# Turning B, K and V in the RWKV scan: the first head of each pair in the array's transposing mode

## The chip, the cores and the metric

The kernel runs on all eight NeuronCores of one Trainium2 chip, as one program with different inputs for each core. The metric is the device time in microseconds of the slowest core. TensorE is called PE here (PEld is its loading of weights), VectorE DVE, ScalarE ACT, GpSimd POOL and SyncE SP. A "pass" is one matrix instruction record on PE; a float32 product of this kernel shows two of them.

## What is computed

One step of a small diffusion backbone: a layer with a retention branch and an RWKV-7 branch, merged, followed by a retrieval of experts (PEER). The change lies in the RWKV-7 branch, whose recurrence is, for each head and token:

```
def step(S, xt):
    r_t, w_t, k_t, v_t, kk_t, a_t = xt
    sk = jnp.einsum('bhvk,bhk->bhv', S, kk_t)
    S = (S * w_t[:, :, None, :] - sk[..., None] * (kk_t * a_t)[:, :, None, :]
         + v_t[..., None] * k_t[:, :, None, :])
    y = jnp.einsum('bhvk,bhk->bhv', S, r_t)
    return S, y
```

There are 8 heads of 64 channels, 1024 latent and 256 context tokens, two directions. All data are float32.

## The kernel before

Each core has 192 tokens of its own (three chunks of 64) and, for the states that reach them, 14 slots of foreign chunks. The function `rwkv` runs the recurrence by chunks. The eight heads lie as four pairs: the first head of a pair on partitions 0 to 63 (`LANES[0]`), the second on 64 to 127 (`LANES[1]`). A unit is one pair of one chunk, and a group is eight units: seven foreign groups (two chunks each), then three own groups (one chunk, both directions).

Of each group the scan needs products with the decayed keys and values, the inverse of a triangular 64 by 64 matrix per unit and head, and B, K and V with tokens and channels exchanged. The work is written out as a list of steps, in the same order for every engine, with semaphores between them:

- `prepare`, job `BA` and `KA` (L1396, own groups L1403): products of B and K with A, masked by DVE (L1605, L1609) into `gb` and `gk`. Job `low` (L1387): one 128 by 128 product for the inversion of the 8 by 8 blocks, which waits for DVE's `compact` (L1619 to L1627) and feeds DVE's `solve` (L1639, L1643).
- `prepare`, jobs `TV`, `TB`, `TK` (L1388 to L1392), the turnings: per unit and head a product of the 64 by 64 operand, held as weights, with the identity `ident`, which leaves its transpose in a bank of PSUM; ACT copies the bank to `vn`, `bn` or `kn` (L1501). The first head's result goes to partitions 0 to 63 of the bank, the second's to 64 to 127. A turning has 8 pairs of products; `TV` of an own group has 4, as both directions share V. The last product of a job raises `prep_s`.
- `invert` (L1417, L1431): three levels of two products each with ACT (L1512) and DVE (L1668 to L1674) between them; the first L1417 of a group waits for DVE's transposition at L1658.
- `carry`: the state taken on by one chunk (parts X at L1453 and L1454, U at L1462, S at L1469 and L1470; Y, L1480 to L1482, for own chunks).

During the inversion of a group the next group is prepared: in the six gaps of the inversion stand BA; compact and KA; TV and low; two solve rows and TB; the other solve rows and TK; nothing. Parts of two carries of the group before stand behind them. PE works strictly in the order of this list, so a longer turning moves everything behind it on PE. The operations before (`own_operands`) and after (`group_norms`, `merge`, `peer`) are blocks of their own with a barrier between them.

Three other places use the transposing mode already: L708 in the retention stage (96 by 128), L2084 and L2119 in the PEER stage (128 by 86).

Of the kernel before, what the change touches and what calls it, by code (L numbers as in the profile page):

```python
# [69 lines left out]
LANES = [slice(0, HD), slice(HD, P)]  # L70
# [1178 lines left out]
def rwkv(nc, constants, fx, fv, fg, ox, ov, og, yT, state_out, states_stored):  # L1249
# [56 lines left out]
    with ExitStack() as ctx:  # L1306
        sb, pb, sem = opener(nc, ctx)
        own_row, own_block, blocks, mar, lev, first, keep, cap, none, init, ident = constants.values()
# [26 lines left out]
        def operand(g, e, j, q):  # L1335

            kind, at, _ = groups[g]
            if kind == "foreign":
                at = slice((at + j // PAIRS) * CH, (at + j // PAIRS + 1) * CH)
                return fv[LANES[e], j % PAIRS, at] if q == 3 else fx[LANES[e], j % PAIRS, (FA, FB, FK)[q], at]  # L1340
            at, (r, p) = slice(at * CH, (at + 1) * CH), divmod(j, PAIRS)
            if q == 3:
                return ov[LANES[e], p, at]
            return ox[LANES[e], p, r, QA:QR + 1, at] if q == 4 else ox[LANES[e], p, r, (QA, QB, QK, None, None, QR)[q], at]
# [21 lines left out]
        with nc.Block() as block:  # L1366
# [8 lines left out]
            def _(pe):  # L1375
                MM = nc.tensor.matmul

                def prepared(g, job):
                    kind, _, units = groups[g]
                    n = number[g, job]  # L1380
                    out = prep[n % PREP]
                    if n >= PREP:
                        pe.wait_ge(read_s[n % PREP], n // PREP)
                    if job == "low":

                        pe.wait_ge(compact_s, g + 1)
                        mm = MM(out[:, 0:units], blocks[:], spread[:, 0:units].rearrange("p j t s -> p j (t s)"), start=True, stop=True)  # L1387
                    elif job in BY_ACT:  # L1388
                        for j in range(PAIRS if kind == "own" and job == "TV" else units):
                            for e in range(2):  # L1390
                                mm = MM(out[LANES[e], j, :], operand(g, e, j, {"B": 1, "K": 2, "V": 3}[job[1]]),
                                        ident[LANES[e], LANES[e]], start=True, stop=True)  # L1392
                    elif kind == "foreign":
                        for j in range(units):
                            for e in range(2):
                                mm = MM(out[LANES[e], j, :], operand(g, e, j, {"B": 1, "K": 2}[job[0]]), operand(g, e, j, 0),  # L1396
                                        start=True, stop=True)
                    else:
                        pairs = out[:].rearrange("p (j q) t -> p j q t", q=2)
                        for p in range(PAIRS):  # L1400
                            j = int(job[2]) * PAIRS + p
                            for e in range(2):
                                mm = MM(pairs[LANES[e], p], operand(g, e, j, {"B": 1, "K": 2}[job[0]]), operand(g, e, j, 4),  # L1403
                                        start=True, stop=True)
                    mm.then_inc(prep_s, 1)
# [79 lines left out]
                for step in steps:  # L1485
                    if step[0] in ("prepare", "invert", "carry"):
                        {"prepare": prepared, "invert": inverted, "carry": carry}[step[0]](*step[1:])
# [1137 lines left out]
```

## Time and profile before

| | us |
|---|---|
| median of 3 runs | 1519.83 (1513.93 to 1520.92) |
| the profiled execution | 1515.88 |
| its span on the slowest core (core 1) | 1513.8 |
| the spans of all cores | 1479.5 to 1513.8 |
| PE busy in the span | 1290.3 (85%), 10616 records |
| DVE, POOL, ACT busy | 871.3, 512.0, 283.5 |
| the scan | from 548.5 to about 775, its turnings from 552 to 736 |

A busy PE is a row of overlapping records: in a stream of products each record lasts longer than the distance to the next start, so the cost of a pass is read from the distance of starts in the timeline, not from its duration. "Idle before" is counted from the end of the last record. The granted clock is a share of 2.4 GHz; its lower level is 0.50, 1.2 GHz.

### The profile page before, as it was taken

The page shows a single profiled execution, that of the slowest core. Times are in us where ns is not written, and L with a number is a line of the kernel's source. Part 1 is how long each engine was busy: PE and PEld are TensorE (multiplying, and loading weights), DVE is VectorE, ACT ScalarE, POOL GpSimd, SP SyncE. Part 2 cuts the span into 40 slices and gives each one's busy share as a digit, 9 for nine tenths or more (in the row PEclk, how much of TensorE's full clock was granted, in tenths as well). Part 3 has the DMA queues.
Part 4 walks back from the last instruction along what each step waited for, and adds up shares of the span by engine and source line. Part 5 has one row for each costly group of instructions (what it writes and reads, how often), then busy time and mean ns, then how long its engine had stood idle before and what let it go on. Part 6 is the DMA issues. An engine that isn't in the chain of part 4 may idle for free. (4 is left out here: it accounts for less than half of the span.)

```text
span 1513.8 us, 25885 instructions; the slowest of 8 cores (1479.5 to 1513.8 us)
## 1 busy us (share of the span) xinstructions
PE 1290.3 (85%) x10616; PEld 898.5 (59%) x10616; DVE 871.3 (58%) x1883; ACT 283.5 (19%) x543; POOL 512.0 (34%) x520
## 2 busy tenths in 40 slices
PE   6579999998778437888868897999998989899995
PEld 4579999996678327888758786343332323333331
DVE  2576621555688986777634156474746575666441
ACT  4210121122486432222120321020000010000000
POOL 1400000000000623776210013556565656566551
PEclk8589999996798669999987777799999999999998
DMA  9625311120443000000035258999999999999993
GB/s 293 216 101 199 148 66 32 53 77 21 164 161 122 21 0 3 4 4 3 3 99 161 84 160 282 296 321 313 321 315 317 315 326 300 309 323 313 320 322 105
DMA packets 74484, 264.82 MB, mean 175 GB/s; under 512 B 12212, under 2 KB 14836, under 8 KB 70400
## 3 DMA queue, kind: packets, MB, share of 16 engines
q0 software_dynamic: 52832, 200.83, 40.9%
q1 hardware_dynamic: 20528, 62.05, 12.4%
q8 instruction: 84, 1.38, 0.4%
q10 hardware_dynamic: 1008, 0.30, 0.1%
q14 instruction: 32, 0.26, 0.1%
HBM read 261.92 MB, written 1.23 MB: 174 GB/s over the span
## 5 line engine op out<-in xcount | busy, mean ns | idle before, releaser
L2326 DVE SCALAR_TENSOR_TENSOR pe_p<-pe_u,pe_xb 128x1024 f32<-128x1024 f32 (+1 forms) x176 | 214.7, 1221 | 242.8 <-issue 184.7
L2137 PE MATMUL pe_acc<-pe_v,pe_ws 128*32 128x512 f32 (+2 forms) x704 | 340.4, 612 | 2.6 <-DVE pe_summed L2345 2.6
L2040 POOL DMA_INDIRECT pe_u<-in_peer_u,pe_idxT x176 | 174.3, 990 | 232.0 <-DVE pe_p L2326 112.6
L2040 POOL DMA_INDIRECT pe_v<-in_peer_v,pe_idxT x176 | 164.6, 935 | 71.4 <-issue 39.6
L2137 PEld LDWEIGHTS pe_acc<-pe_v,pe_ws 128*32 128x32 f32 (+2 forms) x704 | 62.7, 108 | 186.4 <-issue 185.3
L2106 PE MATMUL pe_xb<-pe_x_hi,pe_one 86*128 86x512 f32 x352 | 161.2, 458 | 4.0 <-DVE pe_x_lo L2373 2.1
L2106 PEld LDWEIGHTS pe_xb<-pe_x_hi,pe_one 86*128 86x128 f32 x352 | 68.5, 195 | 149.5 <-DVE pe_p L2326 83.2
L2107 PE MATMUL pe_xb<-pe_x_lo,pe_one 86*128 86x512 f32 x352 | 143.7, 408 | 0.0
L1077 POOL TENSOR_TENSOR oo_rc<-narrow,op_rw_cols 128x768 f32<-128x768 f32 x1 | 2.2, 2182 | 326.9 <-POOLq L96 326.9
L142 PE MATMUL wp_ps<-h_hi,wp_wh 128*128 128x372 f32 (+1 forms) x216 | 75.3, 348 | 12.1 <-DVE wp_wl L357 6.7
L997 PE MATMUL nf_ps<-h_own,nf_w 128*128 128x194 f32 x336 | 64.9, 355 | 12.1 <-ACT narrow L962 12.1
L2107 PEld LDWEIGHTS pe_xb<-pe_x_lo,pe_one 86*128 86x128 f32 x352 | 69.2, 196 | 8.6
L142 PE MATMUL wp_ps<-h_lo,wp_wh 128*128 128x372 f32 (+1 forms) x216 | 73.8, 342 | 0.0
L142 PE MATMUL wp_ps<-h_hi,wp_wl 128*128 128x372 f32 (+1 forms) x216 | 73.7, 341 | 0.0
L997 PEld LDWEIGHTS nf_ps<-h_own,nf_w 128*128 128x128 f32 x336 | 61.9, 208 | 14.8 <-issue 13.4
L2215 ACT ACTIVATE pe_w<-pe_dots 128x8 f32<-128x8 f32 (+1 forms) x24 | 5.0, 209 | 350.2 <-DVE pe_p L2326 309.6
L2075 PE MATMUL pe_acc<-h,ps_w 128*128 128x172 f32 x256 | 52.2, 369 | 9.8 <-PEq L96 6.8
L2075 PEld LDWEIGHTS pe_acc<-h,ps_w 128*128 128x128 f32 x256 | 49.3, 237 | 11.9 <-issue 8.6
L1542 POOL TENSOR_TENSOR rw_ct<-rw_gb,rw_c_lev 128x512 f32<-128x512 f32 (+1 forms) x39 | 43.8, 1144 | 30.9 <-PE rw_py L1417 23.5
L132 DVE SCALAR_TENSOR_TENSOR md_acc<-md_w,act_c,md_acc 128x256 f32<-128x256 f32 x133 | 53.9, 476 | 0.0
L142 PEld LDWEIGHTS wp_ps<-h_hi,wp_wh 128*128 128x128 f32 x216 | 42.3, 196 | 13.6 <-DVE wp_wl L357 7.1
L1417 PE MATMUL rw_py<-rw_tt,rw_ct 64*64 64x64 f32 x960 | 34.7, 220 | 18.1 <-DVE rw_tt L1658 17.2
(430 smaller groups left out, 2512.2 us busy)
## 6 DMA issues: line engine op xcount, KB each, us to landing
md_w<-in_ada_w POOLq DMA_DIRECT2D x17, 1024.0 KB, 7.9
nf_w<-in_w_narrow SPq DMA_DIRECT2D x21, 512.0 KB, 3.8
ps_w<-in_peer_wq SPq DMA_DIRECT2D x16, 512.0 KB, 6.7
raw<-in_w_qkv SPq DMA_DIRECT2D x6, 1024.0 KB, 5.2
wp_w<-in_w_wide SPq DMA_DIRECT2D x9, 512.0 KB
wide<-in_xT SPq DMA_DIRECT2D x8, 559.0 KB
md_lent<-in_ada_w SPq DMA_DIRECT2D x4, 1024.0 KB
mg_wb<-in_w_br SPq DMA_DIRECT2D x8, 512.0 KB, 4.0
```

What stands on the lines that cost most here:

```text
L132: ins = nc.vector.scalar_tensor_tensor(acc, w[:, k, :], c[:, k:k + 1], acc, ALU.mult, ALU.add)
L142: mm = nc.tensor.matmul(out, a, b, start=start and n == 0, stop=stop and n == len(passes) - 1)
L997: mm = MM(ps[m % 2][:], w[m % NW][:, k, :], h_own[:, k, :], start=(k == 0), stop=(k == KD - 1))
L1417: mm = MM(py_[LANES[e], j, :], ct[LANES[e], l, j, :], tt[LANES[e], j, :], start=True, stop=True)
L1542: op = TT(ct[:, k, j, :], gb[g % RING][:, j, 0, :], lev[:, k, r, :].unsqueeze(1).broadcast_to([P, j.stop - j.start, CH]), ALU.mult)
L2040: pool.indirect_dma_start(out=to[0:rows(n)], out_offset=None, in_=table, in_offset=bass.IndirectOffsetOnAxis(ap=idxT[0:rows(n), n:n + 1], ...
L2075: mm = MM(psq[n % 2], w[n % NW][:, k, :], h2[:, k, :], start=(k == 0), stop=(k == KD - 1))
L2106: MM(xb[n % 2][:, at], s, xh[:, t, at], start=True, stop=False)
L2107: mm = MM(xb[n % 2][:, at], s, xl[:, t, at], start=False, stop=True)
L2137: mm = MM(acc[b * BATCH:b * BATCH + size(b), at], wsel[group_of[m] % 2][0:rows(m), i, 0:size(b)], vb[m % NV][0:rows(m), at], start=(k % ST ...
L2215: A(wt[:, at], dots[:, at], ACT.Gelu_apprx_tanh).then_inc(gelu_s, 1)
L2326: V.scalar_tensor_tensor(prod[n % 2][0:r], ub[n % NU][0:r], 1.0, xb[n % 2][0:r], ALU.mult, ALU.mult, accum_out=dots[0:r, n:n + 1]).then_in ...
```

## The change

In the three turnings the first head of each pair is no longer multiplied by the identity but turned with `nc.tensor.transpose`, the array's transposing mode; the weights are the same operand, the moving data the same 64 by 64 block of the identity, the output the same place. The second head keeps its product. Order, waits, banks and the semaphore on the last product of a job stay.

```diff
                     elif job in BY_ACT:
                         for j in range(PAIRS if kind == "own" and job == "TV" else units):
-                            for e in range(2):
-                                mm = MM(out[LANES[e], j, :], operand(g, e, j, {"B": 1, "K": 2, "V": 3}[job[1]]),
-                                        ident[LANES[e], LANES[e]], start=True, stop=True)
+                            first, second = (operand(g, e, j, {"B": 1, "K": 2, "V": 3}[job[1]]) for e in range(2))
+                            nc.tensor.transpose(out[LANES[0], j, :], first, ident[LANES[0], LANES[0]])
+                            mm = MM(out[LANES[1], j, :], second, ident[LANES[1], LANES[1]], start=True, stop=True)
```

## Rows read from the trace of the kernel before

**Rows 1.** Busy time by stretch: the scan without its last chunk, one step.

```profile
core 1: us, PE busy (x) PEld busy (x) DVE busy (x) ACT busy (x) POOL busy (x), PEclk, DMA share, GB/s
548.50:760.00 211.50, 174.26 (x4972) 161.94 (x4973) 153.43 (x382) 47.59 (x92) 112.27 (x124) 0.97 0.01 3
640.95:660.24 19.29, 16.79 (x515) 15.72 (x515) 15.02 (x35) 5.02 (x10) 14.16 (x16) 1.00 0.01 3
```

**Rows 2.** Timeline (start, length, instruction, idle before), PE, in that step.

```profile
640.95 1.15 PE L1417 MATMUL rw_py<-rw_tt,rw_ct 64*64 64x64 f32 x32 [1.26 <-DVE rw_tt L1658]
...
647.23 1.15 PE L1391 MATMUL rw_prep<-rw_c_ident,fv 64*64 64x64 f32 x32
649.64 1.10 PE L1387 MATMUL rw_prep<-rw_spread,rw_c_blocks 128*128 128x512 f32 x2 [1.26 <-DVE rw_spread L1625]
...
652.58 1.15 PE L1391 MATMUL rw_prep<-rw_c_ident,fx 64*64 64x64 f32 x32
...
655.51 1.15 PE L1391 MATMUL rw_prep<-rw_c_ident,fx 64*64 64x64 f32 x32
656.45 0.68 PE L1462 MATMUL rw_pxu<-rw_xs,rw_uu 64*64 64x64 f32 x16
656.91 1.15 PE L1431 MATMUL rw_pt<-rw_uu,rw_yy 64*64 64x64 f32 x32
...
660.24 1.15 PE L1417 MATMUL rw_py<-rw_tt,rw_ct 64*64 64x64 f32 x32 [1.24 <-DVE rw_tt L1658]
```

**Rows 3.** Waits of PE in the scan: total us, times, longest us.

```profile
PE rw_py L1417 <- DVE rw_tt L1658: 17.2, 10, 3.4
PE rw_prep L1387 <- DVE rw_spread L1625: 14.8, 10, 4.0
```

**Rows 4.** L1391's instructions, first and last of four groups (min/median/max ns).

```profile
L1391 PE MATMUL rw_prep<-rw_c_ident,fx x448: 218/218/367, 560.1 to 675.7; 64*64 64x64 f32 x150
...
L1391 PE MATMUL rw_prep<-rw_c_ident,ov x48: 216/218/218, 687.3 to 729.6; 64*64 64x64 f32 x48
```

**Rows 5.** Timeline, PE, retention stage: transpositions (L708) between ordinary products (L698).

```profile
342.56 0.49 PE L708 MATMUL r_shared<-r_ident,r_rot 96*128 96x96 f32 x4
342.89 2.83 PE L698 MATMUL np_ps<-h_own,np_w 128*128 128x194 f32 x16
345.55 0.82 PE L708 MATMUL r_shared<-r_ident,r_rot 96*128 96x96 f32 x8
```

**Rows 6.** Timeline, PE, retention stage: products of three shapes in turn.

```profile
382.18 0.86 PE L733 MATMUL r_po<-r_pm,ret_own 96*64 96x192 f32 x4
382.98 0.86 PE L736 MATMUL r_po<-r_qd,r_edge 64*64 64x192 f32 x4
383.77 0.89 PE L724 MATMUL r_shared<-r_qkT 64*96 64x192 f32 x4
384.58 0.86 PE L733 MATMUL r_po<-r_pm,ret_own 96*64 96x192 f32 x4
```

**Rows 7.** Timeline (PE) and stretches around the clock's fall in the scan.

```profile
680.50 1.94 PE L1403 MATMUL rw_prep<-ox 64*64 64x128 f32 x32
682.24 0.33 PE L1453 MATMUL rw_pxu<-rw_fq,fx 64*64 64x64 f32 x4
...
700.47 1.30 PE L1417 MATMUL rw_py<-rw_tt,rw_ct 64*64 64x64 f32 x32 [2.07 <-DVE rw_tt L1658]
701.49 3.53 PE L1403 MATMUL rw_prep<-ox 64*64 64x128 f32 x32
704.83 0.27 PE L1453 MATMUL rw_pxu<-rw_fq,fx 64*64 64x64 f32 x3
...
697.90:701.30 3.40, 1.33 (x45) 1.23 (x43) 3.12 (x10) 0.00 (x0) 2.25 (x3) 1.00 0.00 0
701.30:704.70 3.40, 3.40 (x42) 3.40 (x39) 1.81 (x3) 0.60 (x1) 3.24 (x4) 0.50 0.02 5
737.00:741.00 4.00, 0.57 (x19) 0.57 (x20) 3.65 (x16) 0.00 (x0) 0.00 (x0) 1.00 0.00 0
```

## The prediction

> **What bounds the kernel now.** I read the stretches by stage first: the change touches only the RWKV scan, which lies in 548.5 to 760 us but for the last chunk; PE is busy 174 of 211.5 us there and hardly a transfer runs (DMA share 0.01) [rows 1]. The stages before and after are separate blocks with a barrier between them, so what the scan gains or loses moves everything behind it by as much; the last third of the run is not touched.
>
> Then the timeline of one step of the scan (one inversion with the preparation of the next group beside it), which repeats every 19.3 us in the middle of the stage [rows 1, 2]. The reader is to see two idle times of PE in it. The turning of V (L1391 at 647.23) issues its 32 records in 0.93 us, which the next such line shows (655.51 to L1462 at 656.45); PE is then free from 648.16 until the product at L1387 starts at 649.64, 1.48 us, since that waits for VectorE's L1625. The turnings of B and K (652.58, 655.51) lie in a run of PE work that ends at 658.78 (L1431 at 656.91, 0.93 us, and the carry's 32 records behind it, 0.94 us); PE is then free until 660.24, 1.46 us, since the next inversion waits for VectorE's L1658 [rows 2]. So VectorE's chain sets the length of a step, and all three turnings lie beside it on PE with 1.48 us and 1.46 us to spare. The waits of the stage say the same in total: PE stood 17.2 us before L1417 and 14.8 us before L1387, ten times each, for VectorE [rows 3]. A record outlives its last start by 0.22 us, so each of these 20 waits is some 0.2 us longer counted from start to start: 36 us of room in all.
>
> **What the change does, part by part.** There are 228 pairs: seven foreign groups turn 8 units three times, 168, and three own groups 4 + 8 + 8, 60. In the trace each product is two passes, four a pair, 912 records in the line's four groups [rows 4]. The change makes one pass of the first head's two: 228 records fewer on PE. Waits, semaphores, banks, copies by ScalarE and the order of the steps stay.
>
> *The pass itself.* The kernel's own transpositions show its price: L708 issues 4 of them, 96 columns each, in 0.33 us, so 0.083 us each, or 0.055 us for 64 columns; an ordinary float32 pass of 194 columns takes 2.66/16 = 0.166 us, again 0.055 us for 64 [rows 5]. The mode is no slower a pass than a product, and a product has two. But a pair of products takes 0.93/8 = 0.117 us, where four passes one after another would take 0.22: the two heads run side by side, each on its own quarter of the array, and the second head alone needs two passes, 0.11 us. Taking a pass from the first head frees its quarter and shortens nothing. Gain from this term: 0.
>
> *The switch between shapes.* Here the price is not in the rows of the line, and I bound it. In the retention stage PE alternates between tiles of three shapes, four passes of 192 columns at a time: 382.18, 382.98, 383.77, 384.58 [rows 6]. Four such passes are 4 x 0.165 = 0.66 us, but the starts lie 0.79 to 0.81 us apart: a change of the array's shape costs 0.13 to 0.15 us, from 64*64 to the 64*96 shape as from any other. All transpositions in this kernel run with more than 64 columns of array (96*128, 128*86), none on a 64*64 quarter, and going from L708 to L698 and back costs nothing that shows, since both take the full width [rows 5]. Lower end for a pair: the transposition runs as a 64*64 tile beside the product, 0.117 us as now. Upper end: it takes another shape, so that the shape changes twice in each pair: 0.055 + 0.117 + 2 x 0.14 = 0.452 us, 0.335 us more. I take the upper end, because every row with a transposition is of the wide shape, and keep the lower for the range.
>
> The Trainium skill (TensorEngine Tiling (Array Packing), Tiling Modes, Key Properties) says that changing the tiling mode, not just the tile, drains the engine; rows 6 agree with 0.13 to 0.15 us a change. The same page (Restrictions and Gotchas, Feature Incompatibilities) lists column tiling and the float32 transposing mode as mutually exclusive; by that the upper end holds, and the time is the sum below.
>
> *The sum at 2.4 GHz.* A turning of 8 pairs grows from 0.93 to 3.6 us, by 2.7 us. In a middle step three of them add 8.1 us; the room takes 1.48 us of V's and 1.46 us of B's and K's, and 5.2 us remain: 19.3 becomes 24.5 us, and PE, no longer VectorE, sets the step. Late next is the carry and the inversion that stand behind B and K in PE's queue, and with them ScalarE's copies and VectorE's L1668; VectorE itself then waits. Over the stage: 228 x 0.335 = 76 us, less the 36 us of room, 40 us. With 0.13 and 0.15 us a change this is 36 and 45 us. If only one change a pair were paid, (0.055 + 0.14) x 228 - 36 = 8 us.
>
> *The clock.* The granted clock of the stage is 0.97 [rows 1]. It fell once in the regular part, at 701.3 to 704.7 us, to 0.50, which is 1.2 GHz; ahead of that PE had 45 records in 3.4 us and stood 2.07 us [rows 7]. The 32 records of L1403 that fell into it took 3.34 us to the next line where those at 680.50 took 1.74: 1.6 us lost by one fall [rows 7]. A turning under the change puts 24 records into 3.6 us, fewer than those 45. The stretch from 737 to 741 with 19 records kept 1.00 [rows 7], so a fall is not certain each time. I take one fall in each of the nine steps with turnings, 14 us; the ends are none and three a step, 0 and 43 us.
>
> The Trainium skill (TensorE: Matmul & The Clock Gate, Part 4: PE-mode transpose) says that transpositions do not count as busy for the clock in the way products do; no row here shows this, and by it the three falls a step of the third rival below are nearer.
>
> Sum: 40 + 14 = 54 us. The profiled execution took 1515.88 us (span 1513.8 and 2.1 around it), so 1570 us for it; the median of the runs is 1519.83, 4 us above it, so 1574 us beside that.
>
> **The rivals.** *No change of shape, or none that drains.* The transposition runs on its quarter beside the second head, or is still issued as two passes. Then no turning gets longer than 0.117 us a pair, and even transposition and product one after the other, 0.172 us, add 16 x 0.055 = 0.9 us to B and K in a step and 0.4 us to V, inside the 1.46 and 1.48 us. The time stays at 1516 to 1524 us. It decides as long as a pair stays under 0.117 + 1.46/16 = 0.21 us. For it: the room is there in every middle step; against it: rows 5 and 6.
>
> *Faster.* PE issues a record each 0.029 us in this line (0.93/32); if that, and not the second head, is the limit, 228 fewer records give 228 x 0.029 = 6.7 us of PE. But V's turning ends 1.48 us before anything waits for PE, and B's and K's run 1.46 us, so what reaches the end is at most the turnings before the first inversion. Even all of it would be 1513 us, still within 0.5%.
>
> *The clock stays low.* If each of the three turnings of a step is followed by a fall, 40 + 43 = 83 us: 1603 us.
>
> **How the numbers follow.** 0.5% is 7.6 us, about what a measurement of this kernel can tell from no change. The likeliest, two changes of shape a pair and about one fall a step, has 0.60; the clock staying low 0.14; no draining change 0.23; faster 0.03, of which 0.02 lies beyond 0.5% for what I have not seen. The likeliest's own range, with one change a pair and no fall at its lower end, is 1528 to 1590 us. For 8 in 10 the range takes in most of the no-change case below and the low clock above: 1517 to 1606 us. Slower by over 0.5%: 0.74; within: 0.24; faster: 0.02.
>
> **What would show it.** The line of the transpositions with 228 records and one pass each, PE at 10388 records instead of 10616; a turning of 24 records that lasts 3.6 us; the shape of the two kinds of record in the same line; middle steps of 24 us or more; the waits of L1417 for L1658 and of L1387 for L1625 gone, and VectorE waiting for PE instead; a granted clock in the scan well below 0.97. I am wrong if a turning still takes 0.93 us, or if it takes 3.6 us and the steps stay at 19.3 us, which would mean that the room is larger than I read it.

## The result, and the profile after

The changed kernel took 1600.62 us (median of 10 runs) where 1574 us were predicted, with a range of 1517 to 1606. Against the kernel before on the same chip the ratio is 1.0531, 95% interval 1.0455 to 1.0607. The profiled execution took 1602.67 us, its span is 1600.6 us on core 1. So it is slower, as forecast, but by some 27 us more than my likeliest case, whose own range ended at 1590. In time it came nearest to the third rival, the clock that stays low (1603 us), to which I gave 0.14; how much of that is luck is said below.

Executions in which one half of the cores ran slower throughout, or that took over 1.5% longer than the fastest of their kernel, are left out of the ratios, the profiled one of the changed kernel (by 0.1 us) among them; in two runs below too few others are left for an interval.

The busy times on the page of the kernel after (engine, us, share of the span, records): PE has 10388 records, as forecast.

```profile
PE 1414.8 (88%) x10388; PEld 972.8 (61%) x10388; DVE 874.0 (55%) x1883; ACT 284.0 (18%) x543; POOL 510.9 (32%) x520
```

Busy time by stretch of the kernel after, core 1: a stretch at the start, six steps of the middle, one step of them, two turnings (614.20 and 627.80) each with what follows it, and last the whole scan; columns as in [rows 1].

```profile
563.10:597.00 33.90, 32.33 (x311) 23.99 (x312) 11.53 (x27) 4.18 (x7) 3.79 (x3) 0.50 0.01 2
602.30:768.00 165.70, 165.70 (x2919) 138.62 (x2917) 93.65 (x221) 30.29 (x60) 83.62 (x94) 0.85 0.01 2
613.02:639.92 26.90, 26.90 (x498) 22.09 (x495) 15.23 (x35) 5.12 (x10) 14.18 (x16) 0.87 0.01 2
614.20:617.60 3.40, 3.40 (x31) 2.39 (x32) 1.85 (x3) 0.60 (x1) 2.40 (x2) 0.99 0.02 5
617.60:621.00 3.40, 3.40 (x70) 3.40 (x68) 0.69 (x1) 0.98 (x2) 0.00 (x0) 0.50 0.00 0
627.80:631.20 3.40, 3.40 (x25) 2.38 (x25) 2.60 (x5) 0.56 (x2) 0.98 (x1) 1.00 0.00 0
631.20:634.60 3.40, 3.40 (x32) 1.90 (x34) 0.00 (x0) 0.58 (x1) 0.00 (x0) 0.50 0.00 0
540.70:844.10 303.40, 296.64 (x5152) 245.88 (x5152) 159.98 (x390) 49.32 (x94) 111.28 (x124) 0.80 0.01 3
```

The reader is to see three things against [rows 1]. PE, 16.79 of 19.29 us in a step before, has no idle time left in a step of 26.90 us. VectorE's busy time in a step has not changed (15.02 and 15.23 us). And the granted clock is 0.80 over the scan where it was 0.97: while a turning runs it is still at 1.00 with 25 to 31 records in 3.4 us, and in the 3.4 us behind it, where PE has its dense products again, it is 0.50, which is 1.2 GHz.

The timeline of PE in the kernel after (start, length, instruction): V's turning at 2.4 GHz, first and last two pairs; and one at 1.2 GHz, its first two pairs and what follows the eighth.

```profile
572.88 0.31 PE L1391 MATMUL rw_prep<-rw_c_ident,fv 64*64 64x64 f32 x1
573.12 0.47 PE L1392 MATMUL rw_prep<-rw_c_ident,fv 64*64 64x64 f32 x2
573.51 0.31 PE L1391 MATMUL rw_prep<-rw_c_ident,fv 64*64 64x64 f32 x1
...
578.00 2.07 PE L1387 MATMUL rw_prep<-rw_spread,rw_c_blocks 128*128 128x512 f32 x2
...
602.34 0.24 PE L1391 MATMUL rw_prep<-rw_c_ident,fv 64*64 64x64 f32 x1
602.51 0.32 PE L1392 MATMUL rw_prep<-rw_c_ident,fv 64*64 64x64 f32 x2
602.76 0.24 PE L1391 MATMUL rw_prep<-rw_c_ident,fv 64*64 64x64 f32 x1
602.94 0.33 PE L1392 MATMUL rw_prep<-rw_c_ident,fv 64*64 64x64 f32 x2
...
605.33 0.24 PE L1391 MATMUL rw_prep<-rw_c_ident,fv 64*64 64x64 f32 x1
605.50 0.33 PE L1392 MATMUL rw_prep<-rw_c_ident,fv 64*64 64x64 f32 x2
605.75 1.13 PE L1387 MATMUL rw_prep<-rw_spread,rw_c_blocks 128*128 128x512 f32 x2
```

A transposition is one record, a second-head product two. From a transposition to the product behind it go 0.17 us, from there to the next transposition 0.25 us. The eight pairs take 605.75 - 602.34 = 3.41 us, 0.427 us each, where a turning took 0.93 us before [rows 2]. At 1.2 GHz they take 578.00 - 572.88 = 5.12 us, 0.64 each.

The loading of weights (PEld) shows a part of what lies in these 0.17 and 0.25 us. The first line is V's first load in the kernel before, the others are those of a pair in the kernel after:

```profile
647.18 0.43 PEld L1391 LDWEIGHTS rw_prep<-rw_c_ident,fv 64*64 64x64 f32 x11
```

```profile
602.34 0.10 PEld L1391 LDWEIGHTS rw_prep<-rw_c_ident,fv 64*64 64x64 f32 x1
602.51 0.19 PEld L1392 LDWEIGHTS rw_prep<-rw_c_ident,fv 64*64 64x64 f32 x2
602.76 0.10 PEld L1391 LDWEIGHTS rw_prep<-rw_c_ident,fv 64*64 64x64 f32 x1
```

Before, the load starts 0.05 us ahead of its product at 647.23 [rows 2], while products of another line run. After, a load starts only where its own transposition or product starts. So the price of a change holds a load that no longer runs ahead, besides whatever time the array needs to empty; no run here separates the two.

The waits in and just behind the scan of the kernel after (total us, times, longest us).

```profile
DVE rw_uu L1668 <- PE rw_pt L1431: 43.8, 10, 6.0
...
PE rw_prep L1387 <- DVE rw_spread L1625: 0.6, 1, 0.6
```

Of the 17.2 us and 14.8 us that PE stood for VectorE before L1417 and L1387 [rows 3], nothing is left but one wait of 0.6 us; now VectorE stands for PE, 43.8 us at L1668 alone, where it stood 1.8 us before.

**How the runs are compared.** What lies behind the scan is the same in all kernels, and yet its length differs from core to core, from 709 to 740 us in the profiled execution before. In that of after it took 756 us on core 1, 17 us more than the longest before, and 710 us on core 2, so I don't count those 17 us to the change. For a finer measure I take from each profiled execution, on each of the eight cores, the time from the start of the scan's first preparing product to the end of its last, and how much of it lay at 1.2 GHz. Means of the eight cores, with the range of the lengths; changes of shape are counted for a turning of eight pairs, and going from a transposition to a product or back is counted as one:

| kernel | changes of shape in a turning | scan, us | at 1.2 GHz, us |
|---|---|---|---|
| before | 0 | 229.4 (225.5 to 233.5) | 23 |
| after | 16 | 301.3 (297.1 to 303.4) | 116 |
| after, again | 16 | 302.2 (297.9 to 306.1) | 118 |
| all transpositions first | 2 | 229.9 (227.4 to 235.7) | 28 |
| in groups of two | 8 | 242.0 (240.4 to 247.4) | 36 |
| only V | 16 in V | 239.7 (234.9 to 246.4) | 33 |
| half of V | 8 in V | 230.3 (227.2 to 233.6) | 25 |
| only B and K | 16 in B, K | 280.1 (273.8 to 289.1) | 81 |
| products and transposition | 16 | 286.0 (283.1 to 290.6) | 76 |
| wide product | 16 | 391.3 (389.6 to 392.5) | 228 |

The scan grew by 72 us, and the time at the low clock by 93 us.

### The profile page after: what moved, and what is told of

It reads as the page before. It is cut to its first block and busy times, and to the rows that moved or that the text cites. A ratio compares the mean times of both kernels' runs of the same rounds, so it can differ in the third digit from the quotient of the medians.

```text
span 1600.6 us, 25429 instructions; the slowest of 8 cores (1548.0 to 1600.6 us)
## 1 busy us (share of the span) xinstructions
PE 1414.8 (88%) x10388; PEld 972.8 (61%) x10388; DVE 874.0 (55%) x1883; ACT 284.0 (18%) x543; POOL 510.9 (32%) x520
## 5 line engine op out<-in xcount | busy, mean ns | idle before, releaser
L2137 PE MATMUL pe_acc<-pe_v,pe_ws 128*32 128x512 f32 (+2 forms) x704 | 353.1, 632 | 2.6 <-DVE pe_summed L2345 2.6
L2106 PE MATMUL pe_xb<-pe_x_hi,pe_one 86*128 86x512 f32 x352 | 164.7, 468 | 2.7 <-DVE pe_x_lo L2373 2.1
L997 PEld LDWEIGHTS nf_ps<-h_own,nf_w 128*128 128x128 f32 x336 | 61.8, 208 | 14.8 <-issue 13.4
L1568 POOL TENSOR_TENSOR rw_fin<-rw_ts,rw_cg 128x256 f32<-128x256 f32 x28 | 22.2, 813 | 87.4 <-DVE rw_ts L1682 87.4
```

Of the source, the lines that this page charges most:

```text
L997: mm = MM(ps[m % 2][:], w[m % NW][:, k, :], h_own[:, k, :], start=(k == 0), stop=(k == KD - 1))
L1568: ins = TT(part[:, r], ts[s % 2][:], over(cg[:, r, :, s], shape), ALU.mult)
L2106: MM(xb[n % 2][:, at], s, xh[:, t, at], start=True, stop=False)
L2137: mm = MM(acc[b * BATCH:b * BATCH + size(b), at], wsel[group_of[m] % 2][0:rows(m), i, 0:size(b)], vb[m % NV][0:rows(m), at], start=(k % ST ...
```

## The experiments

My theory: the loss is the change of the array's shape, twice a pair, as far as it is longer than the room behind the turnings, and the low clock that comes with the drains. Rivals: the transposing mode is itself slow; there is no room; the low clock costs nothing.

**All transpositions of a turning first.** Two changes of shape in a turning in place of 16.

```diff
-                            nc.tensor.transpose(out[LANES[0], j, :], first, ident[LANES[0], LANES[0]])
-                            mm = MM(out[LANES[1], j, :], second, ident[LANES[1], LANES[1]], start=True, stop=True)
+                        for at in range(0, count, 8):
+                            for j in range(at, min(at + 8, count)):
+                                nc.tensor.transpose(out[LANES[0], j, :], operand(g, 0, j, q), ident[LANES[0], LANES[0]])
+                            for j in range(at, min(at + 8, count)):
+                                mm = MM(out[LANES[1], j, :], operand(g, 1, j, q), ident[LANES[1], LANES[1]], start=True, stop=True)
```

> The same transpositions and the same second-head products, but a turning issues its 8 transpositions first and its 8 second-head products behind them: 2 changes of the array's shape in a turning in place of 16. My theory (the loss is the change of shape, and the low clock comes with it): a turning takes 8 x 0.055 + 16 x 0.055 us and two changes of about 0.1 us, 1.5 us, which is 0.6 us more than before; V's 0.6 us lies inside its 1.48 us of room and B's and K's 1.2 us inside 1.46 us, so the scan is as long as before (226 to 234 us from the first inversion's products to the last), its granted clock is back at 0.95 or more, and the ratio to before is 0.995 to 1.006. Rival (the transposing mode itself costs: the pass is slow, or what stands for the clock is that transpositions are not counted): the 228 transpositions are all still there, so the ratio stays at 1.02 or more.

Measured: the scan is as long as before, 229.9 us. The executions kept took 1504.94 and 1511.88 us, those before, on the same chip, 1495.89 to 1513.86 us; that is no difference that these can show. The clock came back less far than I expected: four cores had 18 us at 1.2 GHz, the others 36 or 47, where before had 13 to 29; on core 1 its mean is 0.92. The timeline of this kernel, a turning (L1393 the transpositions, L1395 the products, the last three of them between records of other lines), and its scan by stretch:

```profile
601.65 0.64 PE L1393 MATMUL rw_prep<-rw_c_ident,fx 64*64 64x64 f32 x8
602.21 0.97 PE L1395 MATMUL rw_prep<-rw_c_ident,fx 64*64 64x64 f32 x13
...
603.13 0.22 PE L1395 MATMUL rw_prep<-rw_c_ident,fx 64*64 64x64 f32 x1
```

```profile
548.40:779.60 231.20, 213.61 (x5152) 194.93 (x5152) 158.16 (x390) 48.72 (x94) 112.76 (x124) 0.92 0.02 4
```

Eight transpositions take 0.56 us to the first product (601.65 to 602.21), change of shape included; and the last of the 16 product passes begins at 603.13, so the turning takes some 1.5 us, as reckoned, and disappears in the room. The same 228 transpositions, without the alternation, cost nothing: the mode itself is not slow, and its presence alone does not hold the clock low.

**A wide ordinary product, no transposing mode.**

```diff
-                            nc.tensor.transpose(out[LANES[0], j, :], first, ident[LANES[0], LANES[0]])
+                            MM(out[:, j, :], double(g, j, {"B": 1, "K": 2, "V": 3}[job[1]]), ident[LANES[0], LANES[0]], start=True, stop=True)
```

> No transposing mode at all: the first head is turned by an ordinary product with the identity whose stationary side has 128 columns in place of 64 (the chunk and the one behind it), so that the array's shape is 64 x 128, and the second head's product follows on its quarter and overwrites what the first wrote there. (Where a chunk has none behind it, the first head gets the chunk ahead of it: that part of the output is another one, the work is the same.) My theory (change of shape): two passes of 0.055 us, a change, two passes of 0.055 us, a change, 0.40 to 0.50 us a pair, so 228 x 0.28 to 0.38 = 64 to 87 us less the 36 us of room, 28 to 51 us at 2.4 GHz and something for the clock: ratio 1.02 to 1.055, and turnings of 3.2 to 4.0 us. Rival (it is the transposing mode): the two products one after the other take 0.22 us a pair, 0.10 more, 0.8 us a turning, inside the room but for 0.2 us a step: ratio 0.995 to 1.006.

Measured: ratio 1.1099 (1.1003 to 1.1195), the scan 391.3 us. The side was my theory's, the size far outside what I expected. Timeline, core 3, pairs at 2.4 GHz, the loads of one wide product, and the scan of that core:

```profile
548.95 0.33 PE L1403 MATMUL rw_prep<-rw_c_ident,fv 64*64 64x64 f32 x2
549.21 0.43 PE L1402 MATMUL rw_prep<-rw_c_ident,fv 64*128 64x64 f32 x2
549.57 0.33 PE L1403 MATMUL rw_prep<-rw_c_ident,fv 64*64 64x64 f32 x2
549.82 0.43 PE L1402 MATMUL rw_prep<-rw_c_ident,fv 64*128 64x64 f32 x2
```

```profile
549.20 0.29 PEld L1402 LDWEIGHTS rw_prep<-rw_c_ident,fv 64*128 64x128 f32 x2
```

```profile
542.10:934.20 392.10, 386.50 (x5380) 328.23 (x5380) 159.16 (x390) 49.49 (x94) 110.26 (x124) 0.71 0.01 2
```

The second head's two passes take 0.25 us to the next change of shape, the same as in the changed kernel; here the neighbour's shape is printed, 64*128. The wide product, which I had put at two passes of 0.055 us and a change, takes 0.36 us. Its weights have 128 columns: its two loads take 0.29 us where the second head's two take 0.19, 0.10 us more, and the product takes 0.11 us more than the second head's 0.25. That the loads are the cause was not tested. The pair is 0.61 us and not 0.40 to 0.50, and the scan has 228 us at 1.2 GHz. So an alternation of shapes among ordinary products is enough for both things that the changed kernel shows, longer pairs and a low clock; no transposition is needed for either.

**Both heads by products, then the first once more by a transposition.** The changes of shape stay, PE gets more to do between them.

```diff
+                            MM(out[LANES[0], j, :], first, ident[LANES[0], LANES[0]], start=True, stop=True)
+                            MM(out[LANES[1], j, :], second, ident[LANES[1], LANES[1]], start=True, stop=True)
-                            nc.tensor.transpose(out[LANES[0], j, :], first, ident[LANES[0], LANES[0]])
-                            mm = MM(out[LANES[1], j, :], second, ident[LANES[1], LANES[1]], start=True, stop=True)
+                            mm = nc.tensor.transpose(out[LANES[0], j, :], first, ident[LANES[0], LANES[0]])
```

> Each pair is first turned as before (both heads by products, side by side on their quarters), and then the first head once more by a transposition into the same place. The shape changes twice a pair, as in the changed kernel, and a pair should take 0.117 + 0.055 + 2 x 0.1 to 0.14 us, 0.37 to 0.45 us, no less than the 0.427 us measured in the changed kernel by more than 0.06; but PE has 40 records in a turning where the changed kernel has 24. My theory (besides the changes of shape, 40 us or so of the loss is the clock, which falls as PE has little to do between the drains): the clock falls less often, so that the scan is shorter than the changed kernel's though PE does more: ratio 1.02 to 1.045, low clock in the scan under 80 us where the changed kernel had 103 to 121 us. Rival (the drains are the whole loss, and the low clock lies where it hurts nothing): as long as the changed kernel or longer, ratio 1.05 to 1.07.

Measured: the executions kept took 1561.41 and 1561.77 us, those before, on the same chip, 1495.89 to 1513.86 us. The ratio of the means is 1.039, inside my bounds and below the 1.0455 to 1.0607 of the changed kernel; the scans, 283.1 to 290.6 us against 297.1 to 303.4, say the same. Timeline, core 1, from one pair's transposition (L1393) to the next and on to a third, and the scan of core 3:

```profile
604.03 0.24 PE L1393 MATMUL rw_prep<-rw_c_ident,fv 64*64 64x64 f32 x1
...
604.47 0.24 PE L1393 MATMUL rw_prep<-rw_c_ident,fv 64*64 64x64 f32 x1
...
604.90 0.24 PE L1393 MATMUL rw_prep<-rw_c_ident,fv 64*64 64x64 f32 x1
```

```profile
541.80:827.70 285.90, 278.11 (x5608) 231.00 (x5608) 160.53 (x390) 49.55 (x94) 112.69 (x124) 0.87 0.01 3
```

A pair takes 0.43 to 0.44 us, the same as in the changed kernel (0.427): the first head's products run beside the second's. PE has 456 records more, at the same length of a pair at 2.4 GHz, and the scan is 15 us shorter (286.0 against 301.3), with 76 us at 1.2 GHz in place of 116. If the additional records cost nothing, as the length of a pair says, that is what the low clock costs, 15/40 = 0.38 us for each us of it. Within one kernel it shows too: with B and K alone, the core with 66 us at 1.2 GHz has a scan of 273.8 us and the one with 104 us has 289.1, 0.40 us per us.

**Only V, half of V, only B and K.** Three runs on the room. Each takes the transposition under a condition and the product otherwise; the other two conditions are `job == "TV" and j % 2 == 0` and `job != "TV"`.

```diff
-                            nc.tensor.transpose(out[LANES[0], j, :], first, ident[LANES[0], LANES[0]])
+                            if job == "TV":
+                                nc.tensor.transpose(out[LANES[0], j, :], first, ident[LANES[0], LANES[0]])
+                            else:
+                                MM(out[LANES[0], j, :], first, ident[LANES[0], LANES[0]], start=True, stop=True)
```

> Only V's turnings have the first head transposed (76 of the 228 pairs), B and K are as before. My theory: a V turning grows by 8 x 0.31 = 2.5 us, of which 1.48 us is room, so 1.0 us a step, 9 to 10 us at 2.4 GHz, and 0 to 1.6 us for a fall of the clock in each of nine steps: 9 to 24 us, ratio 1.006 to 1.016. Rival (no room: each pair costs its 0.31 us at the end, and the clock its share): a third of the 80 us, 27 us, ratio 1.018.

> Only every second pair of V's turnings has its first head transposed (38 of the 228 pairs). My theory: 4 x 0.31 = 1.24 us more in a turning, inside the 1.48 us that PE is free behind it: the scan is 226 to 235 us long as before, ratio 0.995 to 1.006, and of the wait of L1387 for VectorE some 0.25 us a step are left. Rival (no room): 38 x 0.31 = 12 us, ratio 1.008.

> Only B's and K's turnings have the first head transposed (152 pairs), V is as before. My theory: 16 x 0.31 - 1.46 = 3.5 us a step, 31 us over nine steps at 2.4 GHz, and for the clock one or two falls a step of 3.4 us, each us of low clock worth 0.4 us: 12 to 24 us. Scan 272 to 284 us, ratio 1.028 to 1.037. Rival (no room): two thirds of the changed kernel's loss, 53 us or more, ratio 1.035.

Measured: only V 1.0154 (1.0080 to 1.0227), scan +10.3 us; half of V 1.0103 (0.9994 to 1.0212), scan +0.9 us; only B and K 1.0384 (1.0340 to 1.0429), scan +50.7 us. The whole-kernel ratios of the first two don't tell the theories apart (half of V lies above my 1.006, with an interval that takes in 1.0); their scans do, against the rival's 27 and 12 us. For B and K alone the ratio, 1.0384, is just above my 1.037, and the scan doesn't tell either: my bounds come to 43 to 55 us more and the rival's 53 us lies in them. There the waits decide. PE's waits for VectorE, first with V alone, then with half of V, then with B and K alone (L1420 and L1387 are the lines of [rows 3], L1417 and L1387):

```profile
PE rw_py L1420 <- DVE rw_tt L1661: 15.8, 10, 3.4
...
PE rw_prep L1387 <- DVE rw_spread L1628: 2.1, 1, 2.1
```

```profile
PE rw_py L1420 <- DVE rw_tt L1661: 17.1, 10, 3.4
...
PE rw_prep L1387 <- DVE rw_spread L1628: 3.8, 5, 2.3
```

```profile
PE rw_prep L1387 <- DVE rw_spread L1628: 14.4, 10, 4.1
```

V's turning uses up the wait at L1387 and leaves the one at L1417; B's and K's do the reverse (no wait of L1420 for L1661 is left). Each turning has its own room, and the two don't lend to each other. With half of V the turning fits: 38 pairs x 0.31 = 12 us of PE, and the scan grew by 0.9 us. The wait at L1387 fell by 11 us as PE took that time. V alone and B and K alone add up to 61 us, the whole to 72: the rest goes with the clock, whose low time grew by 10 and 58 us in the parts and by 93 in the whole, 25 us more, worth 10 us at 0.39.

**Groups of two**, half the changes of shape: the loop of the first experiment with 2 for 8.

> Transpositions in groups of two: two of them, then the two second-head products, so 8 changes of the array's shape in a turning of 8 pairs in place of 16. From the grouped run (0.06 us from one transposition to the next, 0.14 us to the first product, 0.058 us a pass, 0.15 us back): 0.52 us for two pairs, a turning of 2.1 us, 1.2 us more than before. My theory (room of 1.48 us for V and 1.46 us for B and K together): V's is hidden, B and K give 2.4 - 1.46 = 0.9 us a step, 8 us over nine steps, and 0 to 12 us for the clock: scan 238 to 250 us, ratio 1.004 to 1.014. Rival (no room, each pair costs what it grows by): 228 x 0.145 = 33 us and the clock, ratio 1.022 or more.

Measured: ratio 1.0191 (1.0137 to 1.0244), scan 242.0 us, +12.6. The scan is in my theory's bounds, the ratio above them. The timeline shows why my estimate of the sum was low: two pairs take 604.88 - 604.27 = 0.61 us, not 0.52.

```profile
604.27 0.30 PE L1393 MATMUL rw_prep<-rw_c_ident,fx 64*64 64x64 f32 x2
604.50 0.44 PE L1395 MATMUL rw_prep<-rw_c_ident,fx 64*64 64x64 f32 x4
604.88 0.30 PE L1393 MATMUL rw_prep<-rw_c_ident,fx 64*64 64x64 f32 x2
```

With 0.305 us a pair the growth is 228 x 0.188 = 43 us, less 36 of room 7, and the 13 us more at 1.2 GHz are worth 5 at 0.39: 12 us. The rival without room would be 43 us and the clock. The ratio stands for 29 us, more than the scan grew; where the rest lies these runs don't tell.

**The changed kernel again**, beside the last four.

> The changed kernel as it is, beside the next three. Ratio 1.045 to 1.061 as before; scan 297 to 304 us from its first to its last product on each core, with 100 to 121 us of low clock in it.

Measured: ratio 1.0623 (1.0523 to 1.0722), scan 302.2 us with 118 us at 1.2 GHz. The ratio is just above what I had put down, and on two cores so are the other two, 306.1 us and 127 us.

## Why the prediction was right or wrong

**Right: what bounds the scan.** The two idle times of PE in a step were real room and were used up: PE's waits went from 32 us to 0.6, and the parts run alone each used its own [rows 2, 3].

**Not contradicted: no gain from the pass that falls away.** 228 records are gone, and even with all transpositions first the scan is no shorter (229.9 against 229.4 us). But the term was reckoned with the first head beside the second, and in no run did a transposition run beside the second head's product, so none tests it by itself.

**Right, slightly high: two draining changes of shape a pair.** 0.452 us a pair were forecast from rows of another stage [rows 5, 6], 0.427 measured, a turning of 3.41 us for 3.6. At 2.4 GHz that makes 228 x (0.427 - 0.117) = 71 us, less 36 of room, 35 us where the sum had 40. The step at 613.02 agrees: 26.90 us with a clock of 0.87, so 26.90 x 2 x 0.13 = 7.0 us at 1.2 GHz; less 0.39 of each, 24.2 us, where 24.5 was forecast. The Trainium skill (TensorEngine Tiling (Array Packing), Tiling Modes, Key Properties) says that a change of the tiling mode drains the engine; the changed kernel and the wide product agree in that each change costs time, 0.25 us from a second-head product to what follows it in both.

**Wrong in size: the clock.** The step that failed is "I take one fall in each of the nine steps with turnings, 14 us". The scan had 93 us more at 1.2 GHz, as much as 27 falls of 3.4 us or three a step: the upper end that I had named and put away as a rival. They did not all come as such falls: on core 1 it began with 34 us in one piece (563 to 597); in the six steps from 602.30 to 768.00 the clock is 0.85, 165.70 x 2 x 0.15 = 50 us, 8.3 us or two to three falls a step. At 0.39 us for each us the 93 us are 36 us, 22 more than the sum had. Its price for one fall (1.6 us, from one dense stretch [rows 7]) was right to a little high, 0.39 x 3.4 = 1.3 us. What I misjudged was the number. I weighed the single fall of [rows 7] against a sparse stretch without one (737 to 741 us) and settled between, with no row that gives the number; yet every turning of the changed kernel is sparse, and the clock fell not once a step but two or three times. The parts together: 35 + 36 = 71 us, and the scan grew by 72. For a middle step the same sum is 24.2 + 8.3 x 0.39 = 27.4 us, and the six took 165.70/6 = 27.6. With the room of each wait by itself (14.8 + 2 us for V, 17.2 + 2 us for B and K) the sum also comes close to the other runs: 10.5 us for V alone (10.3 measured), 50.4 for B and K (50.7), 12 for groups of two (12.6), 156 for the wide product (162).

**Wrong as a sign: the printed shape.** I expected the two kinds of record to show different shapes. The trace prints 64*64 for both; the change shows only in the starts, and the run with a printed 64*128 behaves alike. That the transposition takes a wider shape is therefore not shown, only that going to it and from it costs what a change of shape costs. The upper end was taken because the kernel's other transpositions are wide, so its size came out on a ground that no run confirms; that much of it is luck.

**The other total.** The median is 79 us above that of before (1600.62 and 1521.50, ten runs each), the scan's mean 72. The metric takes the slowest of eight cores, whose scans differ by 6 us; the rest was not followed up. That the median comes near the third rival's 1603 us is luck in part: its terms, 40 and 43 us, were both too high for the scan, 35 and 36 us, and what the time grew by outside the scan, which it did not forecast, makes up for about half of that.

The Trainium skill (TensorE: Matmul & The Clock Gate, Part 4: PE-mode transpose) says that transpositions don't count as busy for the clock as products do, and by that sentence the three falls were nearer, which is what came. The runs don't show that it is the reason: the wide product has no transposition and twice the low time (228 us), and with all transpositions ahead of the products the low time is nearly that of before (28 against 23 us). What the runs show is that the low clock goes with the alternation, and that with both heads' products between the transpositions there is less of it. The count of passes alone doesn't order the runs: the wide product has four a pair, the changed kernel three, and the wide product has more low time. Why the clock falls stays open.

## What to carry to other kernels

Before mixing a transposition, or any other shape, into a stream of small tiles, count the changes of shape: here a pair grew from 0.117 to 0.427 us by two of them, and grouping eight of a kind took the whole growth of the scan away. Compare the growth with the idle time behind that very job, not with a total over the stage, since V's room did nothing for B and K. And when a change makes PE sparse at each repeat of a loop, reckon the fall of the clock at each repeat, with its price in the dense work that follows: here that was half of the loss.

## What was not expected of the hardware

- More work made the stage shorter: 456 additional passes of products in the scan, in the same 0.43 us a pair, took 15 us off it, since 40 us less ran at 1.2 GHz.
- A two-pass product of 64 columns on a 64*128 shape, between 64*64 tiles, took 0.36 us, where the transposition took 0.17 in its place and two passes on 64*64 take 0.25 with their change of shape; its loads of weights are twice as wide.
- The price of two changes of shape is the same for single pairs and for groups of two: 0.427 - 0.055 - 0.117 = 0.255 us, and 0.61 - 2 x (0.06 + 0.117) = 0.256 us, a little less than the 0.26 to 0.30 us of [rows 6].
